# Query unit 6 moved behind the scores of pair 1 in a fused SSD and sparse attention block

**Trace summary.** The page is one execution under the profiler, slowest core; times in us unless marked ns, Lnnn a source line. Parts: engine busy times, 40 slices in busy tenths (PEclk is TensorE's granted clock), DMA queues, the critical chain, the costliest instruction groups (busy, mean ns, idle before and its releaser), DMA issues.

```text
span 1278.4 us, 19195 instructions
## 1 busy us (share of the span) xinstructions
PE 1252.2 (98%) x6742; PEld 1030.3 (81%) x6742; DVE 763.6 (60%) x1353; ACT 584.2 (46%) x1016; POOL 402.9 (32%) x270
## 2 busy tenths in 40 slices
PE   9999989999999999999999999999999999999997
PEld 7887867777788888888888888888878888888885
DVE  6844876676478777877784111111137849479487
ACT  6325456666444544454453222222356446255364
POOL 3432344545333333333333444444430110201200
PEclk9999989999999999999999999999999999999999
DMA  8523410000122232222222333333543061340501
GB/s 242 157 70 71 93 37 2 1 2 2 49 68 83 66 82 66 78 69 66 80 67 83 92 92 96 98 98 104 175 161 119 17 214 33 110 153 16 201 12 66
DMA packets 172312, 108.40 MB, mean 85 GB/s; under 512 B 25220, under 2 KB 163814, under 8 KB 172262
## 3 DMA queue, kind: packets, MB, share of 16 engines
q1 hardware_dynamic: 172022, 107.65, 28.9%
q10 hardware_dynamic: 240, 0.09, 0.0%
HBM read 104.84 MB, written 2.10 MB: 84 GB/s over the span
## 4 chain that ended last, share of the span: by engine, by line
PE 86%; DVE 5%; ACT 5%; issue 2%; POOL 1%; DMA 1%; SPq 1%; DVEq 0%; ACTq 0%; POOLq 0%
PE bank L2412 20%; PE bank L2034 17%; PE bank L2421 10%; PE bank L2038 9%; PE bank L2516 8%; PE bank L2521 4%; PE bank L2431 2%; PE bank L2257 2%; PE bank L2236 2%; PE bank L2197 2%; ACT prob L1005 1%; PE bank L2094 1%; PE bank L2437 1%; PE bank L2392 1%; PE bank L2303 1%
## 5 line engine op out<-in xcount | busy, mean ns | idle before, releaser
L834 POOL TENSOR_TENSOR wlo<-raw,whi 128x1024 fp32r<-128x1024 f32 x133 | 325.2, 2445 | 718.1 <-ACT whi L1079 388.7
L1079 ACT ACTIVATE whi<-raw 128x1024 fp32r<-128x1024 f32 x96 | 101.8, 1060 | 295.9 <-PE bank L2421 160.0
L2034 PE MATMUL bank<-h_hi,whi 128*128 128x512 f32 x488 | 194.5, 398 | 0.7 <-DVE h_lo L1323 0.7
L2034 PE MATMUL bank<-h_lo,whi 128*128 128x512 f32 x488 | 190.4, 390 | 0.0
L2412 PE MATMUL bank<-h_hi,whi 128*128 128x512 f32 x384 | 150.3, 391 | 1.3 <-DVE grp L1754 0.7
L2412 PE MATMUL bank<-h_lo,whi 128*128 128x512 f32 x384 | 149.4, 389 | 0.0
L2038 PE MATMUL bank<-h_hi,wlo 128*128 128x512 f32 x488 | 120.8, 390 | 0.0
L2034 PEld LDWEIGHTS bank<-h_hi,whi 128*128 128x128 f32 x488 | 91.8, 188 | 21.2 <-DVE h_lo L1323 2.5
L1842 DVE TENSOR_TENSOR mt<-bank,sig 128x512 f32<-128x512 f32 x16 | 11.0, 690 | 161.6 <-PE bank L2421 161.6
L1734 DVE SCALAR_TENSOR_TENSOR grp<-bank,vt,grp 128x511 f32<-128x511 f32 (+2 forms) x96 | 71.8, 748 | 59.1 <-ACT grp L1103 50.2
L2038 PEld LDWEIGHTS bank<-h_hi,wlo 128*128 128x128 f32 x488 | 91.6, 188 | 19.0
(11 more groups left out here) (318 smaller groups left out, 2507.0 us busy)
## 6 DMA issues: line engine op xcount, KB each, us to landing
raw<-in_w_in SPq DMA_DIRECT2D x75, 512.0 KB, 3.9
raw<-in_w_up SPq DMA_DIRECT2D x32, 512.0 KB, 4.1
draw<-in_w_down SPq DMA_DIRECT2D x16, 1024.0 KB, 6.5
raw<-in_w_ssm_branch SPq DMA_DIRECT2D x16, 512.0 KB, 3.6
raw<-in_w_in SPq DMA_DIRECT2D x20, 256.0 KB, 3.7
raw<-in_w_attn_branch SPq DMA_DIRECT2D x8, 512.0 KB, 3.6
raw<-in_w_o SPq DMA_DIRECT2D x8, 512.0 KB, 3.7
x_sb<-in_x SPq DMA_DIRECT2D x4, 512.0 KB, 5.6
```

What stands on the lines that cost most here:

```text
L834: nc.gpsimd.tensor_tensor(wlo[slot][:], raw[slot][:], whi[slot][:].bitcast(F32), ALU.subtract).then_inc(wlo_ready, units)
L1079: nc.scalar.activation(whi[slot][:], raw[slot][:], ACT.Copy).then_inc(whi_ready, 1)
L2034: T.matmul(bank[slot][:], whi[slot][:, k * P:(k + 1) * P], part[:, k, :], start=(k == 0 and n == 0), stop=False)
```

**Old kernel.**

| what | value |
|---|---|
| time, median of 3 runs | 1280.31 us (1279.32 to 1281.02) |
| profiled execution: time, span | 1280.31 us, 1278.4 us |
| busy share of the span | TensorE 98%, VectorE 60%, ScalarE 46%, GpSimd 32% |
| chain that ended last | TensorE 86%, VectorE 5%, ScalarE 5% |
| 137 to 147 us | TensorE busy 10.00 of 10.00 us, granted clock 1.00 |
| 147 to 184 us | TensorE busy 33.13 of 37.00 us, granted clock 0.91 |
| 184 to 200 us | TensorE busy 14.19 of 16.00 us, granted clock 0.89 |
| 200 to 210 us | TensorE busy 10.00 of 10.00 us, granted clock 1.00 |
| ScalarE, one operation | weight split whi 1.06 us; q_plain 0.58; high_q 1.3 for two; exponential of 512 columns 0.69; pT copy 0.60 |
| VectorE, one operation | half of cos_q 0.69 us; rope_q 0.68; low_q 1.40 for two; row maximum of 512 columns 0.68 |

**Task.**

```python
q_r = rope_partial(q, cos, sin)                  # queries: 16 heads of 64
kc = compress(k_c, ...); vc = compress(v_c, ...) # 31 compressed keys and values
# for each block of 128 queries, 4 key groups of 4 heads each:
s_c = einsum(q_nope, kc) * scale                 # compressed branch
p_c = masked_softmax(s_c, cmp_end <= t);  o_c = p_c @ vc
s_s = einsum(q_rot, k_sel) * scale               # selected branch
p_s = masked_softmax(s_s, tok <= t);      o_s = p_s @ v_sel
s_w = einsum(q_rot, kwb) * scale                 # window branch
p_w = masked_softmax(s_w, causal window); o_w = p_w @ vwb
o = gate0 * o_c + gate1 * o_s + gate2 * o_w
```

**Change tried.** Query unit 6 goes behind the scores of pair 1 and the compressed scores (1, 0) on TensorE, so that units 6 and 7 follow each other. On ScalarE and VectorE the work of pair 1 goes ahead of that of unit 6, and the rotation and the split of unit 6 (rope_q, high_q, low_q) moves from the loop over the pairs to a place ahead of it. The centring of the first compressed scores goes ahead of the cosine of unit 5. Two of TensorE's waits follow the new order: they wait for q_ready 8 in place of q_cos_ready 8 and 7.

```diff
--- before.py
+++ after.py
@@ -1040,14 +1040,15 @@
                     src = src[:, 0:width(n)]
                 nc.scalar.activation(to, src, ACT.Copy).then_inc(pT_act, 1)
 
-            for r2 in range(2):
-                exp(0, r2)
             cmp_exp(0)
+            for m in ahead[0]:
+                for r2 in range(2):
+                    exp(m, r2)
+                if m == 0:
+                    high_q(5)
+            q_split(6)
             q_plain(6)
-            for r2 in range(2):
-                exp(1, r2)
-            high_q(5)
-            q_split(6)
+            high_q(6)
             q_plain(7)
             q_split(7)
             for n in range(PAIRS):
@@ -1068,8 +1069,8 @@
                     cmp_exp(n // 8 + 1)
                 if n % 2 == 1 and n >= 3:
                     high_out((n - 3) // 2)
-                if n in (2, 4):
-                    high_q(5 + n // 2)
+                if n == 2:
+                    high_q(7)
             high_out(PAIRS // 2 - 1)
 
             def split_next(landed, done, slot):
@@ -1606,6 +1607,8 @@
             for u in range(6):
                 if u >= 2:
                     low_q(u - 2)
+                if u == 5:
+                    cmp_centre(0)
                 cos_q(u)
                 if u:
                     rope_q(u - 1)
@@ -1613,17 +1616,17 @@
                     low_k(1, u - 1)
                 if u in (2, 4):
                     cmp_read(0, u // 2 - 1)
-            assert ahead[0] == [0, 1]
-            row_max(0)
-            cmp_centre(0)
+            for m in ahead[0]:
+                row_max(m)
             low_q(4)
+            rope_q(5)
             over_sum(0)
-            cos_q(6)
-            rope_q(5)
-            row_max(1)
             cmp_probs(0)
             cmp_read(1, 0)
             low_q(5)
+            cos_q(6)
+            rope_q(6)
+            low_q(6)
             cos_q(7)
             for n in range(PAIRS):
                 for m in ahead[n + 1]:
@@ -1633,12 +1636,12 @@
                 copy_turned(n)
                 if n % 2 == 1 and n >= 3:
                     low_out((n - 3) // 2)
-                if n < 2:
-                    rope_q(6 + n)
+                if n == 1:
+                    rope_q(7)
                 if n == 2:
                     cmp_read(1, 1)
-                if n in (3, 5):
-                    low_q(6 + n // 4)
+                if n == 3:
+                    low_q(7)
                 if n % 8 == 1 and n < 57:
                     cmp_centre(n // 8 + 1)
                 if n % 8 == 3 and n < 59:
@@ -2170,7 +2173,7 @@
                 pe.wait_ge(q_copied, rr * 4 + (2 * pp + 2))
                 to = cmp_bank(rr, pp)
                 if rr and pp:
-                    pe.wait_ge(q_cos_ready, 8)
+                    pe.wait_ge(q_ready, 8)
                 elif rr:
                     pe.wait_ge(cs_read, 2)
                 for i in range(NC):
@@ -2245,7 +2248,7 @@
                 if br == 0 and a >= 2:
                     pe.wait_ge(olo_ready, a - 1)
                 if a == 0:
-                    pe.wait_ge(q_cos_ready, 7)
+                    pe.wait_ge(q_ready, 7)
                 elif a == 1:
                     pe.wait_ge(cs_read, 8)
                 for k in turn_no[n]:
@@ -2273,10 +2276,10 @@
                     cmp_scores(0, u // 2 - 1)
             pe.wait_ge(kklo_ready, 8)
             scores(0)
-            q_unit(6)
             pe.wait_ge(q_cos_ready, 6)
             scores(1)
             cmp_scores(1, 0)
+            q_unit(6)
             q_unit(7)
             for n in range(PAIRS):
                 for m in ahead[n + 1]:
```

**After the run.** Change in run time: +0.57%.

| | median | lowest to highest | ratio to before, 95% interval |
|---|---|---|---|
| before | 1280.31 us | 1279.13 to 1281.02 | |
| changed | 1287.74 us | 1284.87 to 1291.05 | 1.0057 (1.0039 to 1.0076) |

The change costs 7.4 us. Its runs also lie 6 us apart, those of the kernel before 2 us. The profiled execution of the changed kernel took 1289.09 us with a span of 1286.9 us, 8.5 us over the 1278.4 us of before; what follows explains these 8.5 us first.

The account below looks back on a forecast made before the run. TensorE, 98% busy, was taken to bound the kernel. A 3.4 us shift, plus about 1 for another slow-clock stretch, less part of the old 0.68 us wait, made net +3.5 us: 1283.8 us, range 1280.8 to 1286.8.

Parts of the forecast that it names:

- a new gap ahead of pair 1's scores: On TensorE, free at 148.5 us, pair 1's scores wait for unit 5's cosine: a gap of about 2.4 us.
- the cosine's end: Unit 5's cosine, which pair 1's scores need, ends at 150.81 us.
- the price of the slow clock behind that gap: After the gap ahead of pair 1's scores, TensorE runs some 1.5 us of half clock, as after the other gap.
- GpSimd's wait: TensorE's 3.19 us wait at 163.61 for GpSimd's prob vanishes; split and prob run during unit 7, ending near 166.4.
- VectorE must finish unit 6 before pair 2's maximum: From unit 6's end at 160.9, this puts the compressed transpose at 174.0 us, not 170.63; TensorE idles about 5 us.
- the other mis-sized term: In VectorE's work on unit 6, the row swap lands 4.1 us after its product, as at 60.37 to 64.43.
- little is given back: Behind the compressed transposes the same order of work follows, so little of the net +3.5 us is recovered.
- a slow stretch of about 1 us behind the second gap: After TensorE's idling ahead of the compressed transposes, another slow-clock stretch adds about 1 us to the 3.4 us shift.
- part of an old 0.68 us wait gone: Part of TensorE's old 0.68 us wait behind the compressed transposes goes, reducing the loss.
- The way to the other side: Early swap, first gap without clock cost: the removed 3.19 us wait and slow stretch outweigh the 2.4 us gap; 1278.5 us.

**Why the prediction had the direction and the gaps but not the size.**

The forecast was 1283.8 us (1280.8 to 1286.8); the change took the time from 1280.31 to 1287.74 us.

**Main cause.** VectorE runs its queue in order, and the change put two things ahead of work that TensorE waits for. The rotation of query unit 6, with its row swap by four small DMAs, now stands ahead of pair 2's row maximum: VectorE idles 4.75 us for the swap, and TensorE 5.92 us ahead of the compressed transposes. With that rotation back in the loop the kernel took 1283.41 us instead of 1287.74, and with the rotation left there and only its wait for the swap taken away (unit 6 then adds unswapped rows) 1283.57. The first centring now stands ahead of the cosine of unit 5, which pair 1's scores need: with only that put back it took 1284.58 us. With both put back it took 1280.85 us, 1.0008 of the kernel before (0.9998 to 1.0018), though TensorE's new order was kept. Start times below are those of the profiled executions; that of the changed kernel took 1289.09 us.

**Right: a new gap ahead of pair 1's scores.** The forecast said that these scores would wait for the cosine of unit 5, since unit 6 no longer covers it. They do: TensorE's gap ends with that cosine.

**Wrong: its size, 2.4 us forecast, 4.22 measured.** The step that failed took the cosine's end from the trace of before (150.81 us) as if VectorE's queue ahead of it stayed the same. The diff puts the centring there. Its two operations alone (0.42 and 0.43 us) would just about fit into the 0.82 us in which VectorE otherwise waits for ScalarE's copy, but the subtraction reads two SBUF tiles while GpSimd's weight split reads two others, and it took 2.52 us instead of 0.43. With the centring put back the gap was 2.12 us. With the centring left there and GpSimd's subtraction replaced by an operation that only writes, the subtraction took 0.43 us and the gap was 2.12 us as well. The page "SBUF — State Buffer" of the Trainium skill, section "Who interferes with whom", says that a VectorE instruction with two SBUF inputs contends with a GpSimd instruction that reads SBUF and not with one that only writes it; the traces agree on both halves, with 2.52 us in the changed kernel and 0.43 us beside the operation that only writes. The clue stood in the trace of before, where the rotation's sum of two SBUF tiles took 0.68 us at times and 1.3 to 2.1 us at others: one sum of 1.32 us started at 150.73 us while a weight split ran from 149.08 to 151.50.

**Too low for this execution: the price of the slow clock behind that gap, 1.5 us forecast, 2.4 measured.** Pair 1's scores and the compressed scores took 5.25 us instead of 2.88 behind the first gap. The price is not a fixed one: behind gaps of the same size (4.22 and 4.43 us) it was 1.6 us with the wait for the swap taken away and 2.7 us with the rotation put back, and behind the smaller gap that is left when the centring does not hold the cosine (2.12 to 2.15 us) it was 0.1 us in one execution and 1.7 in two.

**Right: GpSimd's wait goes.** The 3.19 us ahead of pair 0's transposes vanished, since the split and the probabilities ran while TensorE made unit 7.

**Right in kind: VectorE must finish unit 6 before pair 2's maximum, and TensorE idles for it.** The forecast had about 5 us there and the compressed transposes at 174.0 us. The gap was 5.92 us and they started at 179.01, 8.4 us later than before instead of 3.4. By the forecast's own terms the gap was 4.3 us and not 5: it had TensorE through with pair 3's scores at 168.8 us, but from unit 7's end at 166.4 the two scores and the transposes between them take 3.3 us (169.81 to 173.09 in the changed kernel), which makes 169.7. The time forecast does not use this term. Unit 6 ended at about 164.4 us instead of 160.9: that carries the 1.8 us of the longer gap, the 0.9 us of the slower clock, and 0.8 us by which this execution was already late before the change acts. The swap landed 5.36 us after its product (166.83 to 172.19) where the forecast took 4.1 from another swap of the kernel before; that is the other mis-sized term, 1.3 us. The four amounts make 4.8 of the 5.0 us by which the shift was forecast too small.

**Right: little is given back.** The delay was 8.38 us at the compressed transposes and 8.5 us at the end. The forecast had a slow stretch of about 1 us behind the second gap and part of an old 0.68 us wait gone; the stretch up to pair 4's scores took 3.97 us where it had taken 3.76 with that wait in it, so 0.9 us came and 0.68 went.

**The way to the other side** was a swap that lands soon enough and a first gap that costs no clock. With the wait for the swap taken away, the kernel took 1283.57 us, 1.0031 of before (1.0020 to 1.0043): even so, it is slower. In its profiled execution a first gap of 4.22 us and a second of 2.02 stand against the removed wait of 3.19. That execution, one of its two fastest, took 1280.80 us: TensorE idled 2.8 us more than before and was busy 2.2 us less, and its clock was full from 165 us on, where it was 0.81 before. So the forecast's 1278.5 us for that side was not reached in any run of it. No run has both an early swap and a first gap that costs no clock.

**What to carry to other kernels.**

When an order of work changes, redo the start time of each awaited result from its own engine's queue in the new order; a time read from the old trace holds only if nothing was put ahead of it. Where it can be avoided, put no operation that waits for a DMA round trip ahead of one that the bottleneck needs soon: the 0.69 us sum of unit 6 cost some 4 us by its wait, and waited for nothing in the loop over the pairs, where it stood before. And check what GpSimd runs at the new place of a VectorE operation with two SBUF inputs.

**What the runs showed of the hardware.**

- VectorE's 128x256 subtraction of two SBUF tiles took 2.52 us while GpSimd subtracted two SBUF tiles (2.34 us), and 0.43 us while GpSimd filled one with zeros (0.95 us).
- Swapping rows within SBUF by four DMAs of 16 KB each took 5.36 us from the end of the product to the start of the sum in the changed kernel: SyncE's issues run about 0.67 us apart, and the last of them landed 3.3 us after it was issued. In the other kernels that wait for this swap it took 5.25 to 5.56 us, and an earlier swap, of the keys, took 4.06 us in the kernel before. Why that one was faster is open.
- Gaps of TensorE cost clock irregularly. Ahead of the same eight transposes a gap of 1.81 us was followed by half speed (1.2 of 2.4 GHz) in the kernel before (1.94 us) and by full speed in the changed one (1.06 us). The table has the gap ahead of pair 1's scores in six executions, and how long these scores and the compressed scores took behind it, where they took 2.88 us without a gap.

| kernel | gap | scores and compressed scores | lost to the clock |
|---|---|---|---|
| changed | 4.22 us | 5.25 us | 2.4 us |
| rotation of unit 6 put back | 4.43 us | 5.62 us | 2.7 us |
| wait for the swap taken away | 4.22 us | 4.45 us | 1.6 us |
| centring put back | 2.12 us | 2.99 us | 0.1 us |
| centring and rotation put back | 2.15 us | 4.60 us | 1.7 us |
| GpSimd only writes | 2.12 us | 4.62 us | 1.7 us |

- The kernels with new gaps spread over 2 to 7 us from run to run, 25 runs of the kernel before over 2.7 us. In most of them the slower runs had the lower mean granted clock: 1278.52 us at 0.998 and 1285.71 us at 0.993 with centring and rotation put back. So comparisons of such kernels need many runs.
